# Four load buffers instead of six for the expert weights of a two-layer backbone

### Which function is being tuned?

```python
D_MODEL, NEXP, TOP_K, D_EXPERT = 1024, 8, 2, 3584

def swiglu(h, wg, wu, wd):
    return (jax.nn.silu(h @ wg) * (h @ wu)) @ wd

def moe_swiglu(h, w_router, wg, wu, wd):
    logits = (h @ w_router).astype(F32)
    top_v, top_i = lax.top_k(logits, TOP_K)
    wts = jax.nn.softmax(top_v, axis=-1)
    combine = jnp.sum(jax.nn.one_hot(top_i, N_EXPERTS, dtype=F32) * wts[..., None], axis=-2).astype(h.dtype)
    out = jnp.zeros_like(h)
    for e in range(N_EXPERTS):
        out = out + combine[..., e:e + 1] * swiglu(h, wg[e], wu[e], wd[e])
    return out
```

### What was edited?

The number of load buffers of the expert units goes from six to four. The two buffers in `qreg` are no longer used; unit k of the experts goes to buffer k mod 4 of `ring`, and its load waits for the `low` of unit k - 4 instead of k - 6. There is one `eready` semaphore for each buffer, so these are four as well. Nothing else differs.

```diff
 UNIT = 2048
 RING = 4
-ERING = 6
+ERING = 4
 WRING = 3
```

### What did one profiled run look like?

One profiled execution on the slowest core, in us unless ns is written; L12 is line 12 of the kernel. 1 busy time (PEld: TensorE's weight loads), 2 busy tenths in 40 slices (PEclk: granted clock), 3 DMA queues, 4 the chain that ended last, 5 costly groups with the idle time before them and its releaser, 6 DMA issues.

```text
span 2312.8 us, 30843 instructions
## 1 busy us (share of the span) xinstructions
PE 2115.5 (91%) x11648; PEld 1773.7 (77%) x11648; DVE 1596.0 (69%) x1668; ACT 1204.0 (52%) x1308; POOL 183.2 (8%) x225
## 2 busy tenths in 40 slices
PE   5999898798998999899596999999999999999993
PEld 2988676577997898787475788888788878888882
DVE  3677355555444777454554889888898979888983
ACT  2543333533334544333532677777677767777771
POOL 2020232001000021222100000000000000000000
PEclk9999999798999999999797999999999999999996
DMA  7545355153554454434051999999999999999990
GB/s 278 183 164 182 126 173 192 45 172 107 190 174 145 147 174 155 138 120 154 9 194 61 331 358 363 351 364 361 336 353 351 361 338 352 358 366 355 361 341 21
DMA packets 254542, 537.87 MB, mean 233 GB/s; under 512 B 9540, under 2 KB 56708, under 8 KB 252356
## 3 DMA queue, kind: packets, MB, share of 16 engines
q1 hardware_dynamic: 250596, 526.11, 64.5%
q0 software_dynamic: 3808, 9.80, 1.3%
HBM read 532.21 MB, written 3.67 MB: 232 GB/s over the span
## 4 chain that ended last, share of the span: by engine, by line
PE 45%; issue 6%; DVE 1%; ACT 1%; POOL 0%; DVEq 0%; POOLq 0%; ACTq 0%
PE ps L1085 27%; PE ps L1088 13%; PE ps L1067 1%; PE ps L1503 1%; PE ps L1515 1%; PE ps L1289 0%; PE ps L1297 0%; PE ps L1299 0%; PE ps L1103 0%; ACT wsp L436 0%; PE ps L1097 0%; DVE tok L2094 0%; DVE hreg L1592 0%; DVE qreg L1607 0%; DVE hreg L1595 0%
## 5 line engine op out<-in xcount | busy, mean ns | idle before, releaser
L441 DVE TENSOR_TENSOR wsp<-ring,wsp 128x2048 fp32r<-128x2048 f32 x341 | 776.8, 2289 | 174.8 <-ACT wsp L436 173.5
L436 ACT ACTIVATE wsp<-ring 128x2048 fp32r<-128x2048 f32 x341 | 650.3, 1915 | 263.1 <-PE ps L1088 262.5
L1085 PE MATMUL ps<-wsp,hT 128*128 128x512 f32 (+1 forms) x3328 | 745.9, 372 | 28.4 <-ACT wsp L436 10.5
L1085 PEld LDWEIGHTS ps<-wsp,hT 128*128 128x128 f32 x3328 | 580.7, 191 | 134.3 <-issue 10.7
L1088 PE MATMUL ps<-wsp,hT 128*128 128x512 f32 (+1 forms) x1664 | 388.7, 367 | 0.1
L1088 PEld LDWEIGHTS ps<-wsp,hT 128*128 128x128 f32 x1664 | 290.1, 189 | 52.3 <-DVE wsp L441 0.5
L1085 PE MATMUL ps<-wsp,fT 128*128 128x512 f32 x1072 | 264.9, 391 | 4.0 <-ACT wsp L436 2.6
L441 DVE TENSOR_TENSOR wsp<-qreg,wsp 128x2048 fp32r<-128x2048 f32 x112 | 252.2, 2288 | 12.5 <-ACT wsp L436 11.8
L1085 PEld LDWEIGHTS ps<-wsp,fT 128*128 128x128 f32 x1072 | 201.5, 189 | 45.9 <-issue 2.8
L436 ACT ACTIVATE wsp<-qreg 128x2048 fp32r<-128x2048 f32 x112 | 212.8, 1916 | 10.8 <-PE ps L1088 10.8
L1812 DVE TENSOR_TENSOR dnx<-ps,dnx 128x512 f32<-128x512 f32 x96 | 66.2, 690 | 109.8 <-PE ps L1299 109.3
(11 more groups left out here) (289 smaller groups left out, 1984.2 us busy)
## 6 DMA issues: line engine op xcount, KB each, us to landing
ring<-in_w_e_up SPq DMA_DIRECT2D x112, 1024.0 KB, 7.6
qreg<-in_w_e_gate SPq DMA_DIRECT2D x110, 1024.0 KB, 6.8
ring<-in_w_e_down SPq DMA_DIRECT2D x110, 1024.0 KB, 6.9
ring<-in_w_in SPq DMA_DIRECT2D x60, 1024.0 KB, 5.3
ring<-in_w_ada SPq DMA_DIRECT2D x48, 1024.0 KB, 5.4
ring<-in_w_ff_gate SPq DMA_DIRECT2D x11, 1024.0 KB, 5.3
ring<-in_w_ff_up SPq DMA_DIRECT2D x11, 1024.0 KB, 5.3
ring<-in_w_ff_down SPq DMA_DIRECT2D x11, 1024.0 KB, 5.6
```

Of the source, the lines that this page charges most:

```text
L436: act.activation(part(u, 0), unit(u), ACT.Copy).then_inc(unit_hi, 1)
L441: dve.tensor_tensor(part(u, 1), unit(u), part(u, 0).bitcast(F32), ALU.subtract).then_inc(unit_lo, 1)
L1085: mm(o, (hi, lo)[x], part(u, 0)[:, c:c + wide], start=(first and x == 0), stop=False)
```

### How long did it take before?

| what | value |
|---|---|
| median of three runs | 2309.73 us (2309.22 to 2310.43) |
| profiled execution: time, span | 2314.62 us, 2312.8 us |
| busy in the span: TensorE matmuls / VectorE / ScalarE | 2115.5 / 1596.0 / 1204.0 us |
| 1200 to 1250 us: TensorE busy, DMA share, GB/s | 36.12 us, 0.30, 106 |
| 1250 to 1400 us: TensorE busy, DMA share, GB/s | 135.34 us, 0.81, 292 |
| 1600 to 1800 us: TensorE busy, VectorE busy, ScalarE busy | 196.92, 173.00, 142.34 us |
| 1600 to 1800 us: granted clock, DMA share, GB/s | 1.00, 0.97, 352 |
| 1400 to 1600 and 2000 to 2200 us: TensorE busy | 200.00, 200.00 us |

### Faster or slower?

Run time stayed within half a per cent, up by 0.4%.

With four buffers the kernel takes 2320.9 us (median of 4 runs, 2316.48 to 2325.15) against 2309.47 us before (4 runs, 2307.34 to 2310.43). The medians are 11.4 us apart. The ratio is put at 1.004, 95% interval 1.0022 to 1.0058: slower by about 9 us, with 5 to 13 us inside the interval. The profiled execution took 2316.48 us and is the fastest of the four, while that of the kernel before took 2314.62 us, more than any of its four runs. So the two traces are only 1.9 us apart: they show the kind of loss, and less of it than a usual run has.

What follows compares the result with a forecast made beforehand. The prediction took TensorE to bound the expert stretch, with the DMA engines nearly full. It added 24 us for the units and 4 us for the first expert to 2309.7 us, about 2338 us, and forecast 2335 us, range 2310 to 2380 us.

Steps and rivals of the forecast that it cites:

- what bounds the stretch: Expert stretch, 1400 to 2200 us: TensorE sets the pace, busy nearly throughout, at 2.95 us per 1 MB unit.
- about two buffers to spare: Load circle with six buffers: 12.1 us needed of 17.7 us, leaving 5.6 us over, the two buffers that go.
- With four, the circle must close in 11.8 us and needs 12.1 us: Expert load circle with four buffers: 3.02 us per unit instead of 2.95 us, over 336 units.
- the time a buffer is held: Expert load buffer, from high copy start to low subtraction end: taken as 5.0 us, between 4.2 and 5.9 us.
- The lasting deficit of 0.07 us per unit: Expert units: each takes 3.02 us instead of 2.95 us, over 336 units about 24 us lost.
- a landing of 7.1 us: Expert loads: each needs about 7.1 us to land, counted as part of the 12.1 us circle.
- The term for the first expert: First expert: it loses two units that were fetched ahead, estimated to cost 4 us.
- The cushion: Three wsp pairs in the expert stretch: they hide short delays, not a lasting deficit; no size in us given.
- The strongest way to the other side: Expert loads: landing falls from 7 to 5.3 us, circle needs 10.3 of 11.8 us, time stays 2310 us; within 0.2%: 0.22.

### Why was the prediction wrong in size?

**The main cause.** A load buffer goes round a circle: it is loaded, ScalarE copies it, VectorE subtracts from it, and the next load into it is issued. With four buffers a load is issued four units ahead, which is 11.8 us at TensorE's pace of 2.95 us per unit. Copy and subtraction hold the buffer for 4.4 us and the load needs about 6.9 us, so the circle closes in the mean, but with hardly any reserve: of the last 300 loads after the change, 100 landed more than 11.8 us after the copy of the unit four back had begun. Where such circles follow one another, ScalarE's copies use up their lead and TensorE stands. The change cost 0.40% (0.22 to 0.58%). Put on the old six buffers, waiting for the unit four back alone cost 0.54% (0.35 to 0.73%); waiting for the unit five back cost 0.05% (-0.08 to 0.18%); four buffers with half-size loads, which land in 3.4 to 3.8 us, cost -0.06% (-0.18 to 0.06%).

**Right: what bounds the stretch, and where the cost arises.** TensorE sets the pace at 2.95 us per unit, and the circle has about two buffers to spare when there are six: before the change a unit had been in its buffer for 6.2 us in the mean when its copy began. After the change ScalarE waited 138.1 us for loads where it had waited for none, and the time went up, as forecast.

**The step that failed: "With four, the circle must close in 11.8 us and needs 12.1 us".** The term that was mis-sized is the time a buffer is held, taken as 5.0 us, between the shortest (4.2 us) and one unit at which VectorE ran behind (5.9 us). Taken from the timeline over the last 300 units before the change, copy start to subtraction end, it is 4.42 us in the mean, and 4.24 us in most; with four buffers it is 4.44 us. With 0.1 us from the subtraction's end to the next issue, a landing of 6.9 us and 0.1 us from there to the next copy, the circle needs 11.5 us, not 12.1 us. The lasting deficit of 0.07 us per unit, 24 us in all, was not there. The loss is uneven instead. Timed by the `silu` copies, of which ScalarE makes one for every six units, some steps took 16.7 to 17.7 us before the change and others 18.6 us. In the profiled execution with six buffers and the wait for the unit four back, which took 2341.3 us, the former lost 20.8 us and the latter nothing. In the changed kernel's own profiled execution, its fastest run, the former lost 4.7 us and the latter nothing. The losses of the two medians, 11 and 14 us, lie between these.

**The direction was in part luck.** With the measured hold time the prediction's own sum, 4.42 us and a landing of 7.1 us, comes to 11.5 us of 11.8 us and forecasts no loss. The spread of the single circles, which made the loss, had no term in it. The forecast of 2335 us also stands 3 us below the sum of 2338 us, without a reason.

**The term for the first expert, 4 us, was nothing.** Its first step, from the first to the second `silu` copy, is 15.5 us before and after, and the next six differ by no more than 0.1 us.

**The cushion was undervalued.** The three `wsp` pairs, the converted weights that wait for TensorE, were said to hide short delays and not a lasting deficit. As the mean circle closes, they hide most: 138.1 us of late loads became a few us of TensorE's time, since ScalarE, which before had waited 152.1 us for the matmuls, had that time to give.

**The strongest way to the other side was half right.** It held that landings fall back to 5.3 us with fewer loads in flight, so that nothing is lost. With three buffers they do (5.2 us, at 3.30 us for a unit and 311 GB/s). With four they stay at 6.6 to 7.1 us, since the kernel still asks for a unit every 2.95 us: the DMA engines are 97 to 99% busy, and most loads are issued while two others are on their way, as with six buffers. In these runs the landing time follows how much is in flight at that pace, and not the number of buffers by itself.

**What stays open.** Why late circles come in spells is not shown. In the changed kernel's execution a load that landed late for its copy had taken 7.1 us in the mean and the others 6.4 us, with the buffer held about as long (4.46 and 4.41 us), so the landings make the difference. The pace of the steps explains a part at most: the steps of 18.6 us (3.1 us for a unit) lost nothing, but the 24 of 16.7 to 17.0 us (2.8 us) and the 14 of 17.7 us (2.95 us, the mean pace) lost the same, 2.3 us each group. No run here varied the order of the steps.

### What carries over to other kernels?

Count the buffers of a load stream by its circle: hold time plus hand-over plus the landing time at the load of that very stage, divided by the pace, and then one buffer more for the spread; here 11.5 us over 2.95 us is 3.9, four were just short and five were as good as six. Take the hold time as a mean over many units and not from one that looks typical. An engine that newly waits for loads is no loss by itself: ask whether it had been waiting for the slowest engine for as long, and look for the stretches where the chain of waits leaves that engine.

### What was not expected of the hardware?

A DMA share of 0.98 can cost nothing. Four buffers with half the bytes in each load brought the share between 1600 and 1800 us from the 0.97 of the six-buffer kernel to 0.59 and took no less time (ratio 0.9994, 0.9982 to 1.0006). One slice of 22.5 us of the kernel before, from 1300 us on, reached 399 GB/s, above its mean of 356 GB/s from 1300 to 2200 us. The Trainium skill, page "HBM Reference", section "Specifications (TRN2)", gives about 358 GB/s as a core's share when both cores of a pair stream and about 425 GB/s for one alone; the slice agrees in exceeding the share, and no stretch read here reached 425.

TensorE's own issue varies from one execution to another. Two steps in which it stalls between instructions, with no wait for data, took 20.4 and 20.7 us in the kernel before, and 17.6 and 19.0 us in the kernel with six buffers that waits for the unit five back, with every other step equal within 0.1 us. Both are steps in which the loop over the experts starts its next round; what makes the stall differ is not shown. That is 4.5 us between two single traces, half as much as the whole effect studied here.
